# Squares of the mixer's third and fourth norm: summed over channel chunks by GpSimd, one TensorE sum for each tile

**Profiler page.** How to read it: one execution, slowest core, us unless ns; L and a number is a source line. 1 busy time by engine, 2 the same in 40 slices (tenths; PEclk the granted TensorE clock), 3 DMA queues, 4 the chain that set the end, 5 groups by cost and what they waited for, 6 DMA issues and landing times.

```text
span 994.5 us, 17620 instructions; the slowest of 8 cores (982.9 to 994.5 us)
## 1 busy us (share of the span) xinstructions
PE 938.4 (94%) x4809; PEld 450.9 (45%) x4809; DVE 449.8 (45%) x720; ACT 388.8 (39%) x749; POOL 501.8 (50%) x498
## 2 busy tenths in 40 slices
PE   4899979899999999899999999999999999999995
PEld 1344735444544544444444444444444444444453
DVE  3498633747657697655443332112222111111446
ACT  2678435656563756555562221111111111111133
POOL 1554264383685856688537763332223333338820
PEclk9899989999999998999999999999999999999998
DMA  8999966410400221060044600045004000000224
GB/s 175 238 213 191 199 118 203 103 25 22 150 1 2 86 91 39 10 161 1 1 73 97 128 2 1 1 72 99 1 1 85 1 1 1 2 1 1 85 86 170
DMA packets 17319, 72.95 MB, mean 73 GB/s; under 512 B 2640, under 2 KB 4816, under 8 KB 13136
## 3 DMA queue, kind: packets, MB, share of 16 engines
q0 software_dynamic: 5184, 32.70, 18.6%
q1 hardware_dynamic: 12048, 39.13, 12.4%
HBM read 89.85 MB, written 14.68 MB: 105 GB/s over the span
## 4 chain that ended last, share of the span: by engine, by line
PE 76%; DVE 7%; issue 5%; ACT 4%; POOL 4%; another core or an unknown queue 1%; DMA 1%; DVEq 0%; SPq 0%; ACTq 0%; POOLq 0%
PE psum L384 30%; PE psum L794 21%; PE psum L650 4%; PE psum L749 4%; PE psum L399 3%; POOL sb_scr L1810 3%; PE psum L640 3%; PE psum L453 2%; DVE sb_scr L1318 2%; PE psum L845 2%; DVE sb_scr L1351 1%; PE psum L369 1%; DMA sb_xt<-xp 1%; DVE sb_scr L1498 1%
## 5 line engine op out<-in xcount | busy, mean ns | idle before, releaser
L384 PE MATMUL psum<-sb_scr,sb_wreg 128*128 128x512 bf16 x1248 | 285.9, 384 | 0.9 <-DVE sb_Sst L1366 0.7
L1490 DVE TENSOR_TENSOR sb_xt<-sb_xt,psum 128x512 f32<-128x512 f32 x184 | 123.9, 686 | 312.4 <-PE psum L794 284.0
L2021 POOL TENSOR_TENSOR sb_scr<-sb_scr 128x512 bf16<-128x512 f32 x128 | 131.9, 1039 | 204.1 <-ACT sb_scr L1271 204.1
L1271 ACT ACTIVATE sb_scr<-psum 128x512 f32<-128x512 f32 x128 | 76.3, 597 | 348.6 <-PE psum L384 321.9
L384 PEld LDWEIGHTS psum<-sb_scr,sb_wreg 128*128 128x128 bf16 x1248 | 122.5, 99 | 147.1 <-issue 8.1
L794 PE MATMUL psum<-sb_scr,sb_wreg 128*128 128x512 bf16 x736 | 161.6, 379 | 0.0
L1318 DVE SCALAR_TENSOR_TENSOR sb_scr<-sb_xt,sb_gains,psum 128x512 bf16<-128x512 f32 x128 | 87.0, 742 | 87.0 <-ACT psum L884 87.0
L794 PEld LDWEIGHTS psum<-sb_scr,sb_wreg 128*128 128x128 bf16 x736 | 71.9, 98 | 87.0
L1798 POOL TENSOR_TENSOR sb_scr<-sb_xt 128x512 bf16<-128x512 f32 (+1 forms) x48 | 53.3, 1130 | 69.5 <-DMA sb_xt<-x 30.4
L1810 POOL TENSOR_TENSOR sb_scr<-sb_xt 128x512 f32<-128x512 f32 x72 | 74.8, 1039 | 18.2 <-DVE sb_xt L1490 9.0
L1810 POOL TENSOR_TENSOR sb_scr<-sb_scr 128x512 f32<-128x512 f32 x54 | 68.4, 1266 | 7.7
(11 more groups left out here) (160 smaller groups left out, 1144.8 us busy)
## 6 DMA issues: line engine op xcount, KB each, us to landing
sb_wreg<-w_ff POOLq DMA_DIRECT2D x12, 1024.0 KB, 12.1
sb_xt<-xp SPq DMA_DIRECT2D x16, 512.0 KB, 9.6
sb_xt<-x SPq DMA_DIRECT2D x16, 512.0 KB, 21.1
y<-sb_xt SPq DMA_DIRECT2D x16, 512.0 KB, 2.9
sb_scr<-w_ff POOLq DMA_DIRECT2D x4, 1024.0 KB, 18.7
sb_wreg<-w_in POOLq DMA_DIRECT2D x3, 1024.0 KB, 32.8
sb_wreg<-w_in POOLq DMA_DIRECT2D x4, 512.0 KB, 10.1
sb_wreg<-w_xk POOLq DMA_DIRECT2D x2, 1024.0 KB, 20.4
```

The costliest lines, as they stand in the source:

```text
L384: ins = pe.matmul(bank[b], w[:, kc, c0:c0 + 128], src[:, kc, :], start=(kc == 0), stop=(kc == 7))
L1271: a.activation(out=rtmp[i % 3], in_=bank[b], func=AF.Relu).then_inc(s_relu, 1)
L1490: v.tensor_tensor(x[:, dc, :], x[:, dc, :], bank[b], ALU.add).then_inc(s_res, 1)
L2021: p.tensor_tensor(uT[c % 2][:, fc, :], r, r, ALU.mult).then_inc(s_u, 1)
```

**Starting point.**

| what | value |
|---|---|
| time, median of 3 runs | 990.86 us (989.4 to 992.27) |
| profiled execution: its own time | 996.0 us |
| profiled execution: span of its slowest core (core 5) | 994.5 us |
| TensorE busy | 938.4 us, 94% of the span |
| GpSimd busy | 501.8 us, 50% of the span |
| VectorE busy / ScalarE busy | 449.8 us / 388.8 us |
| chain of work that ended last: TensorE, VectorE, ScalarE, GpSimd | 76%, 7%, 4%, 4% |
| stretch 200 to 245 us: TensorE / GpSimd busy | 44.03 us / 28.62 us |
| stretch 260 to 287 us: TensorE / GpSimd busy | 27.00 us / 18.48 us |
| stretch 287 to 317 us: TensorE / VectorE busy | 28.94 us / 22.00 us |
| GpSimd's idle time just before its first `kd_of` (at 182.65 us) | 13.07 us |

**Task.**

```python
def rmsnorm(x, g):
    xf = x.astype(jnp.float32)
    y = xf * lax.rsqrt(jnp.mean(xf * xf, axis=-1, keepdims=True) + EPS)
    return (y * g.astype(jnp.float32)).astype(x.dtype)
...
h = rmsnorm(x, norm_mix_g[l])                       # the norm that the change touches
z = jnp.einsum('bsd,de->bse', h, w_in[l])
q_pre, f_pre, i_pre, g_pre, p = jnp.split(z, split_at, axis=-1)
...                                                 # gated recurrence on q, f, i, g
o_b = multiscale_pool(p, w_pool[l], pool_scale[l])  # causal window means of p
mixed = jnp.concatenate([o_a, o_b], axis=-1).astype(x.dtype)
x = x + jnp.einsum('bse,ed->bsd', mixed, w_out[l])
...                                                 # cross-attention, MLP, final norm
```

**Change tried.** The norms m2 and m3 are made by `squares_sum` as the later ones are: GpSimd multiplies each chunk by itself in float32 and adds it to a running sum, 8 multiplications and 7 additions for a tile; the last addition writes bfloat16 into `sq[0]`, and TensorE makes one matmul with the ones, where the eighth one stood. The two float32 buffers are those of the window means (`ptmp`), so the sum of m2 stands behind all of `windows(0, ...)`, and the sum of m3 behind `windows(2, (0,))`. All of m2's sum now stands ahead of `kd_of(0, 0)`; before, four of its squares did and the other four came in `body(1)`. The whole of m3's sum stands where its eight squares stood.

```diff
-SUMMED = ("X1", "X2", "X3", "F0", "F1", "F2", "F3", "Z0", "Z1")
-SQ4 = ("m2", "m3", "X0")
+SUMMED = ("m2", "m3", "X1", "X2", "X3", "F0", "F1", "F2", "F3", "Z0", "Z1")
+SQ4 = ("X0",)
...
                 def sums_of(*kcs):
                     for kc in kcs:
-                        sums(nxt, kc)
+                        if i == 3:
+                            sums(nxt, kc)
+                        elif kc == 7:
+                            sums_one(nxt)
...
-                acc, sqf = (view(86.5, 2048), view(88.5, 2048)) if n[0] == "Z" else (Lb[:, 0], Lb[:, 1])
+                acc, sqf = ((view(86.5, 2048), view(88.5, 2048)) if n[0] == "Z" else (Lb[:, 0], Lb[:, 1]) if n[0] != "m"
+                            else (ptmp[0][:, 0:512], ptmp[1][:, 0:512]))
...
                 p.wait_ge(s_sq, sq_n(n, 7) - 8)
+                if n[0] == "m":
+                    p.wait_ge(s_pw, pw[0, 3, "halo"] if n == "m2" else pw[2, 0, "halo"])
                 step(acc, src[:, 0, :], src[:, 0, :], ALU.mult)
...
                 p.tensor_tensor(sq[0], acc, sqf, ALU.add).then_inc(s_sq, 8)
+                if n[0] == "m":
+                    p.wait_ge(s_sq, sq_n(n, 7))
...
                 if i == 0:
                     windows(0, (0, 1, 2, 3))
-                    squares("m2", xt[:, MSLOT[2]], loaded(MSLOT[2], 3), range(4))
+                    squares_sum("m2", xt[:, MSLOT[2]], loaded(MSLOT[2], 3))
                 elif i == 1:
...
-                    windows(1, (0,))
-                    next_squares(range(4, 8))
-                    windows(1, (1, 2, 3))
+                    windows(1, (0, 1, 2, 3))
                 elif i == 2:
                     windows(2, (0,))
                     kd_of(1, 1)
                     decayed_q(1, 1)
-                    next_squares(range(8))
+                    squares_sum("m3", xt[:, MSLOT[3]], loaded(MSLOT[3], 3))
                     windows(2, (1, 2, 3))
```

**Estimate beforehand.** The prediction took TensorE to set the mixer's pace: m3 costs 4.4 to 6 us, m2 gives back 1.2 us, net 3.2 to 4.8 us slower. Forecast 994.5 us, range 990.0 to 998.5.

**Effect.** Change in run time: +1.5%.

The changed kernel takes 1006.04 us (median of 4 runs, 1002.16 to 1007.52) against 990.62 us of the kernel before on the same chip: ratio 1.0149, 95% interval 1.0119 to 1.0178. That is above my range of 990.0 to 998.5 us. The profiled execution took 1004.74 us itself; its slowest core has a span of 1003.2 us, and the eight cores lie between 993.2 and 1003.2 us, against 982.9 to 994.5 us before. Some executions show one die at a lower granted clock and take longer; they are left out of all the times and comparisons that follow.

The account below looks back on a forecast made before the run.

Parts of the forecast that it names:

- A sum matmul costs 0.22 us, 1.5 us for each tile.: TensorE in the mixer: 14 fewer sum matmuls at 0.22 us save 3.0 us at most, 1.5 us per tile.
- m3's sum is ready 5.7 us after TensorE stands at it.: Ahead of m3's value projections: sum ready at 290.4, TensorE there at about 284.7, so it idles for 5.7 us.
- m2 gives back 1.2 us, as GpSimd had 13.07 us idle there.: Ahead of the first decayed key: m2's longer sum delays it some 2 us, unfelt by TensorE; 1.2 us gained.
- m3 costs 4.4 us by the stall, the sums saved taken off.: TensorE's wait for m3's late sum: the low end of m3's cost, forecast as 4.4 to 6 us.
- The window means end 9 us later and, with VectorE's scans, add 1 to 2 us.: Three window means behind m3's sum end at 308, where ScalarE refills their buffers and VectorE scans, adding 1 to 2 us.
- Nothing behind gives it back.: Behind m3, where TensorE sets the pace: nothing returns the net loss of 3.2 to 4.8 us.

**Why the prediction was right or wrong.**

Forecast was 994.5 us, 3.6 us over the 990.86 us of before; measured were 1006.04 us against 990.62. The direction was right and the size was not.

The main cause: GpSimd had no room in `body(2)` for the 19.25 us of m3's float32 sum where 8.3 us of squares stood, and the window means behind it came 11.1 to 12.6 us later. Two waits of TensorE follow from that, one behind the other. It idles ahead of the sum, for 5.4 us on four cores and for 7.1 on the other four. And when the sum alone was made early (after four of the eight chunks, half of the squares left out of the norm, GpSimd's work left as it was), TensorE idled for 11.02 us behind ScalarE, which waited for the window means' buffers, and the kernel still took 1003.46 us against 989.3 of the kernel before. Only when the window means too were put ahead of the other four chunks did it come down to 998.3 us, against 991.2. With m3 alone changed the kernel took 1000.8 us against 989.3, ratio 1.0114. The second cause is the float32 work itself, which the traces show lengthening VectorE's operations where the two meet: with m2 as before, m3's sum early and its window means in time, the kernel still took 997.0 us against 991.2.

- *A sum matmul costs 0.22 us, 1.5 us for each tile.* Right: TensorE reached m3's sum 1.3 us sooner.
- *m3's sum is ready 5.7 us after TensorE stands at it.* The mechanism was right, the size on half of the cores: the chain took 19.25 us where the same chain for a later norm had taken 19.2, and the wait was 5.4 us on four cores and 7.1 on the others. The 5.7 us were read from a core that had run at half clock for a while ahead of the sum and so reached it 1.6 us later than six of the eight cores; that they nearly came true on four cores is luck, as these had such a dip after the change.
- *m2 gives back 1.2 us, as GpSimd had 13.07 us idle there.* Wrong, and the sign too. With m2 alone changed the kernel took 994.4 us against 989.3, ratio 1.0059 (1.0033 to 1.0085). Idle time of GpSimd was counted as free; but in it VectorE works out of SBUF. The pair of scans went from 2.34 to 3.36 us, a copy of 128x8 from 0.17 to 1.01, a cast behind them came late and TensorE waited 2.36 us for it, where it had waited 0.29. The decayed key came 6.5 us later instead of 2; that TensorE would not feel this was right.
- *m3 costs 4.4 us by the stall, the sums saved taken off.* Too small: the granted clock was left out. It was 0.52 in the 3.8 us behind the stall, and at half speed again behind the next wait and early in the next body, 1.7 to 1.8 us each time and 5.2 in all. The first two of these dips stand on all eight cores after the change and on none before. The third follows no stall and stands on seven cores; before, two cores had one, later in the same body. With the stall filled with 24 matmuls the clock stayed at 1.00 behind it, but the kernel took 1003.94 us against 989.3, ratio 1.0152: what the clock gave back went for the most part into the next wait, so the 5.2 us say where the time stood and not what it would give to remove them.
- *The window means end 9 us later and, with VectorE's scans, add 1 to 2 us.* They ended 12.6 us later: the 9 us were read from the core named above, where the squares had taken 9.9 us with 1.8 us of waiting in them, against 8.3 on core 4. The 1 to 2 us were right as a size in the changed kernel, where the output projection's wait grew from 1.06 to 2.24 us. But I took it for a small addition to the stall, and it stands behind it as a wait of its own: 11.02 us as soon as the stall is gone.
- *Nothing behind gives it back.* Not quite: from the first attention score to the end the median core takes 636.3 us where it took 638.2, 1.9 us less. The MLP is the same within 0.1 us.

So the step that failed is the sum of the terms: it priced one wait, at full clock, and took GpSimd's added work elsewhere as free. The failed terms are m2's (some 3 us on the median core instead of -1.2) and the clock (5.2 us, not in the sum). Those two are worth 9.4 us. Added up, 3.0 (m2) + 5.4 (stall) + 5.2 (clock) + 1.2 (longer wait for the copy) - 1.3 (sums) - 1.9 (behind the mixer) makes 11.6 us, and the medians of the stretches, 1.2 + 7.7 + 4.0 - 1.9, make 11.0, where the median core lost 10.7. What the slowest core adds to that, 4.7 us, is not explained.

**What to carry to other kernels.**

Ask of added work on a helper engine not only whether its own result is in time, but what stands behind it in its order, and look for the second wait before pricing the first: removing the first alone may win nothing. An idle stretch of GpSimd is free only where VectorE isn't at work out of SBUF, on two operands above all. Price a new stall of TensorE with the half speed behind it: here 1.8 us behind 5.4 us of idling, and 1.7 us behind 2.2. And read a wait on more than one core: the one that the forecast was read from had a half-clock stretch ahead of it that most others had not.

**What the runs showed of the hardware.**

- TensorE's granted clock also fell without a long stall: at 257.6 to 261.0 us of the changed kernel's core 4 it was 0.52 behind a run of small transposes and score matmuls with TensorE busy for 94% of that time. Such dips, 1.7 us each, sit in different places on different cores, and with m2 alone changed six cores had one where two had it before.
- A GpSimd multiplication of one float32 128x512 tensor by itself (two equal operands) took 1.04 us, one that adds two tensors of the same size 1.27 us; a collision with VectorE made them up to 2.14 us long.
- VectorE's shortest operations are lengthened most in proportion: copies of 128x8 and 128x16 took 0.17 us with GpSimd idle and up to 1.62 us (a copy of 128x16 in the kernel before) next to GpSimd's work.
